# Moving four modulation units from the first feed-forward block to the second layer's attention

## The edit

The four ada units (1, 12) to (1, 15), which together make layer 1's shift of the feed-forward norm, stood behind the down-projection units 1, 3, 5 and 7 of layer 0. Now they stand behind units 2, 3 and 4 of layer 1's `in` projection and behind unit 2 of its output projection. Both the order of the loads and VectorE's program follow the table.

```diff
 _order = [(0, 20 + _i) for _i in range(4)] + [(1, _i) for _i in range(12)] + [(1, 16 + _i) for _i in range(4)]
 _f = [("gu", 0, _i) for _i in range(2, 22)]
 ADA_AFTER.update({_u: [_a] for _u, _a in zip(_f, _order)})
-ADA_AFTER.update({("wd", 0, 1 + 2 * _i): [(1, 12 + _i)] for _i in range(4)})
+ADA_AFTER.update({("in", 1, 2): [(1, 12)], ("in", 1, 3): [(1, 13)], ("in", 1, 4): [(1, 14)], ("wo", 1, 2): [(1, 15)]})
 ADA_AFTER.update({("gu", 1, 4 + 4 * _i): [(1, 20 + _i)] for _i in range(4)})
```

## What the kernel has to compute

```python
for l in range(2):
    mod = silu(c) @ ada_w[l] + ada_b[l]          # 1024 x 6144 weights a layer
    shift_m, scale_m, gate_m, shift_f, scale_f, gate_f = split(mod, 6)
    h = rms_norm(x, g_pre_mix[l]) * (1.0 + scale_m) + shift_m
    proj = h @ w_in[l] + b_in[l]
    q, k, v, u = split(proj, ...)
    mix = concatenate([attention(rotary(q), rotary(k), v), pool_mixer(u)]) @ w_out[l]
    x = x + gate_m * rms_norm(mix, g_post_mix[l])
    h = rms_norm(x, g_pre_ffn[l]) * (1.0 + scale_f) + shift_f
    f = (silu(h @ w_gate[l]) * (h @ w_up[l])) @ w_down[l]
    x = x + gate_f * rms_norm(f, g_post_ffn[l])
```

## Baseline

| what | value |
|---|---|
| time, median of 3 runs | 1245.95 us (1243.55 to 1251.03) |
| the profiled execution: its time, its span | 1251.03 us, 1249.0 us |
| TensorE busy | 1150.4 us (92%) |
| VectorE busy | 841.2 us (67%) |
| ScalarE busy | 649.0 us (52%) |
| chain that ended last | PE 72%, DVE 14%, DMA 7%, ACT 5% |
| loads of `raw_w`, 1024 KB each | 219, median 5.0 us from issue to landing |

### Its profile

One profiled execution on the slowest core, in us unless ns is written; L12 is line 12 of the kernel. 1 busy time (PEld: TensorE's weight loads), 2 busy tenths in 40 slices (PEclk: granted clock), 3 DMA queues, 4 the chain that ended last, 5 costly groups with the idle time before them and its releaser, 6 DMA issues.

```text
span 1249.0 us, 19799 instructions
## 1 busy us (share of the span) xinstructions
PE 1150.4 (92%) x7931; PEld 1047.0 (84%) x7931; DVE 841.2 (67%) x1324; ACT 649.0 (52%) x1132; POOL 50.3 (4%) x67
## 2 busy tenths in 40 slices
PE   2758899899987999999989999999999999999998
PEld 2546798889976789999888789999989878999996
DVE  4898887679778566555577566665666756765664
ACT  4434653334565464434565666555555656655453
POOL 3200100000020000000000000000000000000000
PEclk9978999899999999999999999999999999999999
DMA  7977589999839257559535235655545433555540
GB/s 287 326 284 265 188 300 318 287 290 387 306 108 211 75 195 283 199 212 285 175 124 201 74 134 192 218 187 180 192 162 170 156 102 135 172 200 203 174 163 34
DMA packets 37835, 254.57 MB, mean 204 GB/s; under 512 B 4560, under 2 KB 4848, under 8 KB 9456
## 3 DMA queue, kind: packets, MB, share of 16 engines
q1 hardware_dynamic: 34416, 242.50, 56.5%
q0 software_dynamic: 2608, 8.84, 2.1%
q10 hardware_dynamic: 720, 1.97, 0.4%
HBM read 252.21 MB, written 1.08 MB: 203 GB/s over the span
## 4 chain that ended last, share of the span: by engine, by line
PE 72%; DVE 14%; DMA 7%; ACT 5%; issue 2%; ACTq 0%; DVEq 0%; POOL 0%
PE bank L473 22%; PE bank L475 22%; PE bank L474 22%; DMA raw_w<-weights 5%; DVE lo_w L1420 5%; DVE raw_w L1430 3%; PE bank L480 3%; ACT gtok L1075 1%; DMA start<-vectors 1%; ACT hi_w L1069 1%; PE bank L520 1%; DMA sinks<-sink_rows 1%; DVE prob L1536 1%; DVE in_lo L1516 1%; DVE smax L1539 1%
## 5 line engine op out<-in xcount | busy, mean ns | idle before, releaser
L1420 DVE TENSOR_TENSOR lo_w<-raw_w,hi_w 128x1024 fp32r<-128x1024 f32 (+4 forms) x370 | 433.1, 1193 | 145.6 <-ACT hi_w L1069 144.4
L1069 ACT ACTIVATE hi_w<-raw_w 128x1024 fp32r<-128x1024 f32 (+4 forms) x370 | 370.5, 1027 | 192.3 <-PE bank L475 100.1
L473 PE MATMUL bank<-in_hi,lo_w 128*128 128x256 f32 x1408 | 398.2, 283 | 7.6 <-DVE lo_w L1420 7.6
L474 PE MATMUL bank<-in_lo,hi_w 128*128 128x256 f32 x1408 | 395.0, 281 | 0.0
L475 PE MATMUL bank<-in_hi,hi_w 128*128 128x256 f32 x1408 | 395.0, 281 | 0.0
L473 PEld LDWEIGHTS bank<-in_hi,lo_w 128*128 128x128 f32 x1408 | 266.3, 189 | 10.7 <-DVE lo_w L1420 8.2
L474 PEld LDWEIGHTS bank<-in_lo,hi_w 128*128 128x128 f32 x1408 | 265.8, 189 | 1.9 <-issue 0.5
L475 PEld LDWEIGHTS bank<-in_hi,hi_w 128*128 128x128 f32 x1408 | 266.4, 189 | 0.0
L473 PE MATMUL bank<-hi_w,in_lo 128*128 128x256 f32 (+2 forms) x544 | 176.6, 325 | 30.4 <-DVE in_lo L1516 12.5
L474 PE MATMUL bank<-lo_w,in_hi 128*128 128x256 f32 (+2 forms) x544 | 173.4, 319 | 0.0
L475 PE MATMUL bank<-hi_w,in_hi 128*128 128x256 f32 (+2 forms) x544 | 173.0, 318 | 0.0
(11 more groups left out here) (203 smaller groups left out, 1019.3 us busy)
## 6 DMA issues: line engine op xcount, KB each, us to landing
raw_w<-weights SPq DMA_DIRECT2D x219, 1024.0 KB, 5.0
raw_w<-weights SPq DMA_DIRECT2D x8, 640.0 KB, 5.9
rows<-mod_rows POOLq DMA_DIRECT2D x7, 512.0 KB, 9.3
rows<-norm_rows POOLq DMA_DIRECT2D x5, 512.0 KB, 5.0
raw_w<-weights SPq DMA_DIRECT2D x2, 832.0 KB, 4.4
const<-const_table SPq DMA_DIRECT2D x1, 1538.0 KB, 9.4
raw_w<-weights SPq DMA_DIRECT2D x2, 768.0 KB, 4.7
shared<-bias_rows POOLq DMA_DIRECT2D x2, 640.0 KB, 8.4
```

The source lines that it names most:

```text
L473: nc.tensor.matmul(o, st[1], mv[0], start=start, stop=False, **kw)
L474: nc.tensor.matmul(o, st[0], mv[1], start=False, stop=False, **kw)
L1069: nc.scalar.activation(hi_w[:, m % NSPLIT, cut], raw_view(unit)[:, cut], ACT.Identity).then_inc(*sig("hi_w", unit, i))
L1420: nc.vector.tensor_tensor(lo_w[:, m % NSPLIT, cut], raw_view(unit)[:, cut], hi_w[:, m % NSPLIT, cut].bitcast(F32), ALU.subtract).then_inc( ...
```

## A guess before measuring

The load stream was taken to set the pace in places in layer 0's feed-forward block, VectorE to lead into layer 1's softmax. 8 us gained less about 7 us lost gave no change that matters: 1245 us, range 1237 to 1253 us.

## Timing with the edit

Slower: a run takes 0.61% more time than it did.

The changed kernel takes 1253.2 us (median of 8 runs, 1249.42 to 1258.67) against 1245.85 us of the kernel before (8 runs beside it). The ratio is 1.0061, with a 95% interval of 1.0044 to 1.008: slower by 0.6%, 7.6 us.

The account below looks back on a forecast made before the run.

Parts of the forecast that it names:

- the strongest way to a slower time: Layer 1's attention: slow row writes hold up three moved units, softmax some 12 us late, 1252 us; slower by over 1%: 0.06.
- The gain: Layer 0's feed-forward block, where the units leave: 8 us gained of 9.8 us of waits and slow clock.
- the slow clock behind the waits: Layer 0's feed-forward block: granted clock 0.71 for 10 us after the first wait, worth 2.9 us.
- VectorE's own passes: Ahead of layer 1's softmax: four units take 9.8 us, gaps take in 5.3 us, the remaining 4.4 us delay the softmax.
- the loads get tighter: Where the units arrive, before layer 1's softmax: units come just in time, adding 2.5 us, between nothing and 8 us.
- the right row: Profile row for the stretch where the units arrive: load stream falls to 49 GB/s while a modulation row is written out.

## Looking back

### Why the prediction came out too low

The prediction was 1245 us, no change that matters, in a range from 1237 to 1253 us. The measured 1253.2 us is slower by 0.6%, just past the top of the range. The cause is the one behind what the prediction gave as the strongest way to a slower time (1252 us): slow writes of modulation rows hold up loads in the attention. It expected them to hold up the loads of the second, third and fourth moved unit; the two loads that set the pace were those of matmul units that follow moved ones in the list.

**The gain was sized right.** It was put at 8 us: three of the four 1 MB loads leave a stretch of the feed-forward block in which TensorE waits for the load stream, and the slow clock behind the waits goes with them. With the four units left out altogether the kernel took 1237.92 us against 1243.7 us, a ratio of 0.9935, or 8.1 us; by the interval of the ratio (0.9909 to 0.9962) it lies between 4.7 and 11.3 us. TensorE's waits for split weights in this block went from 8.8 us to 1.5 us in the traces of the kernel before and the changed one. The two standstills of 4.2 and 2.7 us (235 to 240 and 275 to 280 us) came behind row writes too: in the kernel before GpSimd waited 12.6 us and 13.5 us for the writes that it issued at 218.4 and 258.3 us. Whether faster writes would have given the gain there without moving a unit was not tested.

**VectorE's own passes were nearly right.** The prediction counted 9.8 us of passes, of which gaps take in 5.3 us, and a cost of 4.4 us. With the slow row writes out of the way, the stretch from layer 1's norm to its softmax grew by 4.5 us: the passes take 9.2 us, and of the two gaps one is filled wholly and the other by 2.1 of 2.6 us. That the two figures agree so closely owes something to luck, as the two small errors cancel.

**The step that failed is the size of "the loads get tighter".** For it the prediction added 2.5 us, between nothing and 8 us. It measured about 10 us. This is the main cause of the outcome: the moved units turned loads that used to land before they were needed (20 and 4.4 us before, for the two that now set the pace) into loads that the way to the softmax waits for, in the very stretch in which GpSimd writes modulation rows to HBM as 1024 elements of 4 bytes. In the changed kernel a load issued at 348.8 us, while the first such write was under way, moved nothing until 352 us; the stream was at 46 GB/s from 352 to 358 us, and at 376 GB/s from 358 to 362 us, after the write had landed at 356 us. At the end of the second write it was at about 120 GB/s (368 to 374 us). The two loads on the chain of waits took 12.2 and 17.3 us, where the median load of the whole kernel takes 4.9 us.

With everything in its new place and only three row writes made in runs of 32 bytes, the kernel took 1241.02 us, a ratio of 0.9978 in place of 1.0061: 10.3 us came back, give or take some 4 us by the intervals of the two ratios. A smaller part of this may come from the 512 KB read-backs of the rows, which came earlier as well. The loads alone, without the passes, kept the kernel slow (1251.16 us, ratio 1.004), while the passes alone cost 6.6 us over the kernel without the units (1243.72 us), of which about 1 us came from waits which that experiment added.

In the kernel before, the same fast writes shortened the loads of this stage from 12.1 to 16.1 us to 4.9 to 7.1 us and gave nothing in time (ratio 1.0013, 0.9993 to 1.0034). Slow loads were there all along; nothing waited for them until the units were moved.

The page "DMA: Bandwidth & Descriptors" of the Trainium skill, section "Rules for kernel authors", says that a DMA whose last dimension is not contiguous becomes one descriptor for each element, and advises to rearrange it. The runs agree with the advice: GpSimd waited 9.6 us for the first write with 4-byte elements and 1.4 us with runs of 32 bytes, and what the kernel lost by it, it lost in the waits for another queue's loads. The same section advises to issue a DMA early and to wait on it late; the kernel before agrees, as its loads of 12.1 to 16.1 us in this stage, begun early enough, cost nothing that can be measured.

**What the prediction had in hand.** It had read the right row, 49 GB/s while a modulation row is written out, and named the delay as its rival. What it left out was to put the new start times into it: a load starts when the unit four places ahead of it in the list has been used, so it had to ask which unit that is for each load in the new list, and whether that start falls into a row write. The trace before also had the length of such a load, 12.1 to 16.1 us in this stage. Two such loads in series, each some 7 to 12 us longer than the median, already exceed the 2.5 us that were counted.

The sum by the runs, in shares of the kernel before: 8.1 us gained, 15.7 us lost, of the latter 10.3 us to loads held by row writes and the remaining 5.4 us by the traces mostly to the passes. That is 7.6 us slower; each of the parts carries some 3 to 4 us either way.

### What to carry to other kernels

Moving a load in a ring moves the start of every load within the ring's depth behind it: write down for each what frees its buffer, when that happens, and what else the DMA queues do at that time. Take the length of a load from the stage that it will run in, not from the whole kernel: here it was 12 to 16 us against a median of 5.0 us. A transfer of a few kilobytes in 4-byte elements is not cheap because it is small: here, during one of 4 KB and right behind it, the loads on another queue ran at 0 to 66 GB/s for 9 us (349 to 358 us), against 376 GB/s after that. Work taken from a stage that waits for loads gained 8.1 us there, and lost more because the stage that received it began to wait for loads as well.

### What the runs showed of the hardware

A 4 KB write of 1024 single elements kept loads on another queue from moving without keeping the DMA engines visibly busy (a share of 0.08 from 346 to 352 us). The DMA view of the changed kernel from 349 to 352 us, when a 1 MB load had been issued at 348.8 us and the row write was under way:

```profile
DMA packets 0, 0.00 MB, mean 0 GB/s; under 512 B 0, under 2 KB 0, under 8 KB 0
```

and from 352 to 354 us:

```profile
DMA packets 16, 0.13 MB, mean 66 GB/s; under 512 B 0, under 2 KB 0, under 8 KB 0
## 3 DMA queue, kind: packets, MB, share of 16 engines
q1 hardware_dynamic: 16, 0.13, 76.9%
```

So the load waited about 3 us with no packet recorded, and then its first 16 packets took 1.5 us each (76.9% of 16 engines for 2 us, by 16 packets). A load that was issued at 339.1 us, with no write under way, had its first 16 packets between 340 and 341 us, at 0.8 us each (79.8% for 1 us):

```profile
q1 hardware_dynamic: 16, 0.13, 79.8%
```

Where inside the write path the load is held isn't settled by these runs; that the form of the write decides it is shown by the fast writes, with which the loads got faster in both kernels.
